# Delta-rule projections: the order of silu, padding, lengths and turned keys

### What is the reference?

```python
def l2_normalize(t):
    t32 = t.astype(jnp.float32)
    return (t32 * lax.rsqrt(jnp.sum(t32 * t32, axis=-1, keepdims=True) + NORM_EPS)).astype(t.dtype)
...
    def prep(cols, conv_fn):
        q, k, v, z, b_fwd, b_bwd, a_fwd, a_bwd = cols
        qkv = jax.nn.silu(conv_fn(jnp.concatenate([q, k, v], axis=-1), conv_w))
        q, k, v = jnp.split(qkv, 3, axis=-1)
        q = l2_normalize(to_heads(q, DN_HEADS)) * (DN_HEAD_DIM ** -0.5)
        k = l2_normalize(to_heads(k, DN_HEADS))
        v = to_heads(v, DN_HEADS)
```

### What does the change do?

Six things change, all in this stage. ScalarE makes silu ahead of the next padding copy from block 4 on (before: behind it, but for blocks 8 and 9). On TensorE the sums of squares 6 and 7 come ahead of the turn of block 8, product 11 follows the turn of block 9 at once, and the spreading of the inverse roots comes behind the last product, in six banks in place of two. VectorE applies all lengths behind the last convolution, keys first. The head gate's roots, inverses and outputs come behind the first padding copies and between the first convolutions, and its spread and the gates' sums change places. ScalarE's copies of the turned blocks 8, 9 and 10 are moved. The keys are turned head by head, each as soon as its length is applied, in banks by head; before, they were turned by token block after all lengths.

```diff
--- before.py
+++ after.py
@@ -2148,9 +2148,9 @@
 
     q_unit, s_unit, r_unit = rooted(8, 1, 1)
     k_unit, p_unit = few_roots(6)
-    lengths_of = [flat(dq[:, 2 * i:2 * i + 2, :]) for i in range(2)] + [dk[:, j, :] for j in range(4)]
-    length_columns = ([[4 * i + n for n in range(4)] for i in range(2)] +
-                      [[8 + 4 * n + j for n in range(NT)] for j in range(4)])
+    lengths_of = [dk[:, j, :] for j in range(4)] + [flat(dq[:, 2 * i:2 * i + 2, :]) for i in range(2)]
+    length_columns = ([[8 + 4 * n + j for n in range(NT)] for j in range(4)] +
+                      [[4 * i + n for n in range(4)] for i in range(2)])
 
     def squares_act(o):
         at = o * T if o < 4 else 4 * T + (o - 4) * TT
@@ -2179,17 +2179,21 @@
         dve.wait_ge(std_done, r_unit + 1)
         dve.reciprocal(root, root).then_inc(roots_known, 1)
 
+    def spread_bank(i):
+
+        return psum[(6, 7, 0, 1, 2, 3)[i]]
+
     def length_spread_pe(i):
         pe.wait_ge(roots_known, k_unit + 1)
         if i >= 2:
-            pe.wait_ge(l2_done, i - 1)
+            pe.wait_ge(dn_padded, 7 + i)
         for n, c in enumerate(length_columns[i]):
-            ins = mm(psum[6 + i % 2][:, n * P:(n + 1) * P], root[:, c:c + 1].broadcast_to([P, P]), ident)
+            ins = mm(spread_bank(i)[:, n * P:(n + 1) * P], root[:, c:c + 1].broadcast_to([P, P]), ident)
         ins.then_inc(roots_spread, 1)
 
     def lengths_dve(i):
         dve.wait_ge(roots_spread, p_unit + i + 1)
-        dve.scalar_tensor_tensor(lengths_of[i], lengths_of[i], P ** -0.5 if i < 2 else 1.0, psum[6 + i % 2], MUL,
+        dve.scalar_tensor_tensor(lengths_of[i], lengths_of[i], 1.0 if i < 4 else P ** -0.5, spread_bank(i), MUL,
                                  MUL).then_inc(l2_done, 1)
 
     def delta_inputs():
@@ -2223,27 +2227,24 @@
                 if o == 0:
                     hg_sums()
                 elif o == 1:
+                    gates_pe()
+                elif o == 2:
                     hg_spread()
-                elif o == 2:
-                    gates_pe()
                 if 3 <= o <= 8:
                     length_sums_pe(o - 3)
                 if o == 8:
                     pe.wait_ge(*dn_exp(1))
-                if o >= 9:
-                    turn_v(o - 1)
                 if o == 9:
                     length_sums_pe(6)
                     length_sums_pe(7)
-                elif o == 10:
-                    length_spread_pe(0)
-                    length_spread_pe(1)
-                elif o == 11:
-                    length_spread_pe(2)
-                    length_spread_pe(3)
-            turn_v(11)
+                if o in (9, 10):
+                    turn_v(o - 1)
+            for i in range(4):
+                length_spread_pe(i)
+            turn_v(10)
             length_spread_pe(4)
             length_spread_pe(5)
+            turn_v(11)
 
         def on_act():
             def padding(o):
@@ -2269,37 +2270,38 @@
             gates_begin_act()
             hg_squares()
             act.wait_ge(padded, 4)
-            hg_roots()
             padding(0)
             padding(1)
+            hg_roots()
             for o in range(DN_BLOCKS):
                 dst = parts(o)[2]
                 if o == 1:
                     gates_end_act()
                 act.wait_ge(dn_sum, o + 1)
-                if o + 2 < DN_BLOCKS and o not in (8, 9):
+                if o < 4:
                     padding(o + 2)
                 act.activation(dst, dst, ACT.Silu).then_inc(dn_silu, 1)
                 if o < 8:
                     squares_act(o)
-                if o == 8:
-                    length_roots_act()
-                if o >= 9:
-                    copying(o - 1)
-                if o in (8, 9):
+                if 4 <= o < DN_BLOCKS - 2:
+                    if o == 8:
+                        copying(8)
+                        length_roots_act()
                     padding(o + 2)
+                if o == 10:
+                    copying(9)
+                    copying(10)
             copying(11)
 
         def on_dve():
             gates_dve()
-            hg_invert()
-            hg_outputs()
             for o in range(DN_BLOCKS):
+                if o == 1:
+                    hg_invert()
+                elif o == 2:
+                    hg_outputs()
                 if o == 10:
                     length_roots_dve()
-                elif o == 11:
-                    lengths_dve(0)
-                    lengths_dve(1)
                 grid, line, dst = parts(o)
                 cw = cst("dn_conv")[:, 9 * o:9 * o + 9]
                 lat3 = (dst if o < 4 else dst[:, T:TT]).rearrange("p (r c) -> p r c", r=GR)
@@ -2324,7 +2326,7 @@
                                          ADD).then_inc(V.sem, V.one())
                 dve.wait_ge(V.sem, V.n)
                 dve.scalar_tensor_tensor(dst[:, 0:T], line[:, 2:2 + T], cw[:, 5:6], dst[:, 0:T], MUL, ADD).then_inc(dn_sum, 1)
-            for i in range(2, 6):
+            for i in range(6):
                 lengths_dve(i)
 
         on_pool()
@@ -2334,19 +2336,23 @@
 
     delta_inputs()
 
+    def key_bank(h):
+
+        return psum[(6, 7, 0, 1)[h]]
+
     def turn_keys():
         def on_pe():
-            pe.wait_ge(l2_done, 6)
-            pe.wait_ge(dv_copied, 4)
-            for n in range(NT):
-                for h in range(HH):
-                    ins = pe.transpose(psum[2 + n][:, h * P:(h + 1) * P], dk[:, h, n * P:(n + 1) * P], ident)
+            for h in range(HH):
+                pe.wait_ge(l2_done, h + 1)
+                for n in range(NT):
+                    ins = pe.transpose(key_bank(h)[:, n * P:(n + 1) * P], dk[:, h, n * P:(n + 1) * P], ident)
                 ins.then_inc(kn_turned, 1)
 
         def on_act():
-            for n in range(NT):
-                act.wait_ge(kn_turned, n + 1)
-                act.copy(kn[:, n, :], psum[2 + n]).then_inc(kn_copied, 1)
+            for h in range(HH):
+                act.wait_ge(kn_turned, h + 1)
+                act.copy(kn[:, :, h * P:(h + 1) * P],
+                         key_bank(h).rearrange("p (n c) -> p n c", n=NT)).then_inc(kn_copied, 1)
 
         on_pe()
         on_act()
```

### Where does the old version spend its time?

How to read it: one execution, slowest core, us unless ns; L and a number is a source line. 1 busy time by engine, 2 the same in 40 slices (tenths; PEclk the granted TensorE clock), 3 DMA queues, 4 the chain that set the end, 5 groups by cost and what they waited for, 6 DMA issues and landing times. The chain is left out here.

```text
span 1943.1 us, 23896 instructions
## 1 busy us (share of the span) xinstructions
PE 1787.5 (92%) x9782; PEld 1497.6 (77%) x9782; DVE 1210.5 (62%) x1872; ACT 593.1 (31%) x724; POOL 108.5 (6%) x252
## 2 busy tenths in 40 slices
PE   7999898999999999999997698798899899999996
PEld 2667587999888799989886564697898788778885
DVE  1465846999555498962125776566673454497884
ACT  1121223333100333335252222100001443367672
POOL 0210000111100000000003300000000000000000
PEclk9897999999899899998899988899899799999998
DMA  9762005888554567740041010000000453498891
GB/s 401 257 264 96 1 1 217 324 324 322 219 217 173 206 257 277 276 196 1 1 195 65 1 38 28 1 1 1 1 1 1 174 216 131 152 370 325 343 339 51
DMA packets 39553, 313.90 MB, mean 162 GB/s; under 512 B 4384, under 2 KB 4384, under 8 KB 20896
## 3 DMA queue, kind: packets, MB, share of 16 engines
q1 hardware_dynamic: 20736, 243.35, 32.1%
q0 software_dynamic: 18720, 69.21, 9.8%
HBM read 311.50 MB, written 1.05 MB: 161 GB/s over the span
## 5 line engine op out<-in xcount | busy, mean ns | idle before, releaser
L151 PE MATMUL bank<-arena,ring 128*128 128x256 f32 (+2 forms) x1520 | 388.2, 417 | 14.0 <-PEq L224 4.8
L151 PEld LDWEIGHTS bank<-arena,ring 128*128 128x128 f32 x1520 | 289.7, 197 | 100.2 <-issue 52.9
L151 PE MATMUL bank<-arena 128*128 128x128 f32 (+5 forms) x2132 | 294.8, 302 | 45.4 <-DVE arena L1954 12.2
L151 PEld LDWEIGHTS bank<-arena 128*128 128x128 f32 (+3 forms) x2132 | 258.8, 196 | 68.0 <-DVE arena L1921 16.0
L151 PE MATMUL bank<-ffn_in_parts,gate_up_high 128*128 128x512 f32 x704 | 248.4, 395 | 0.0
L2818 DVE TENSOR_TENSOR expert_low<-ring,expert_high 128x2048 fp32r<-128x2048 f32 x96 | 215.5, 2287 | 45.9 <-ACT expert_high L2814 45.9
L2814 ACT CAST expert_high<-ring 128x2048 fp32r<-128x2048 f32 x96 | 178.6, 1910 | 62.6 <-PE bank L151 58.5
L151 PE MATMUL bank<-ffn_in_parts,ring_low 128*128 128x256 f32 x704 | 197.4, 280 | 0.0
L452 DVE SCALAR_TENSOR_TENSOR arena<-arena,silu_c 128x1024 f32<-128x1024 f32 x126 | 156.2, 1279 | 6.1 <-DMA arena<-back 6.0
L151 PEld LDWEIGHTS bank<-ffn_in_parts,gate_up_high 128*128 128x128 f32 x704 | 132.2, 188 | 28.2 <-issue 0.5
L151 PE MATMUL bank<-expert_high,slot_tokens_high 128*128 128x512 f32 x320 | 129.6, 405 | 9.0 <-DVE x L2986 6.0
(11 more groups left out here) (313 smaller groups left out, 2386.2 us busy)
## 6 DMA issues: line engine op xcount, KB each, us to landing
ring<-stream SPq DMA_DIRECT2D x43, 3072.0 KB, 10.9
ring<-moe SPq DMA_DIRECT2D x96, 1024.0 KB, 5.1
arena<-back POOLq DMA_DIRECT2D x128, 512.0 KB, 5.1
par<-params SPq DMA_DIRECT2D x1, 2818.0 KB, 17.6
ring<-stream SPq DMA_DIRECT2D x1, 2048.0 KB, 25.2
x<-xin SPq DMA_DIRECT2D x1, 1024.0 KB, 5.2
arena<-ctx SPq DMA_DIRECT2D x1, 1024.0 KB, 7.3
arena<-ctx POOLq DMA_DIRECT2D x1, 1024.0 KB, 5.0
```

Source lines behind the costliest of these rows:

```text
L151: return pe.matmul(out_, lhsT, rhs, start=start, stop=stop, **kw)
```

### What were the times without the change?

| | before |
|---|---|
| median of 3 runs | 1947.69 us (1945.42 to 1948.63) |
| the profiled execution | 1945.1 us, its span 1943.1 us |
| TensorE busy | 1787.5 us (92%) |
| VectorE busy | 1210.5 us (62%) |
| ScalarE busy | 593.1 us (31%) |
| mean granted TensorE clock | 0.94 |
| the stage of the change, from its first product to the first matmul of the next stage | 1123.26 to 1237.73 us |
| products 4 to 9 in the trace | six of 7.1 us, starts at 1145.86, 1153.17, 1160.49, 1167.80, 1175.56, 1183.32 us |
| one convolution of 12 steps | 1191.20 to 1197.02 us |

### What happened to the run time?

Run time went down by 0.96%.

| | before | after |
|---|---|---|
| median | 1948.16 us (1945.42 to 1949.7, 4 runs) | 1927.67 us (1924.55 to 1932.27, 4 runs) |
| ratio | | 0.9904, 95% interval 0.9885 to 0.9923 |
| the profiled execution, its span | 1945.1, 1943.1 us | 1932.27, 1930.3 us |
| TensorE busy | 1787.5 us | 1785.6 us |
| start of the stage (first matmul of product 0) | 1123.30 us | 1130.71 us |

The stage alone accounts for 18.5 us. The profiled execution of after was the slowest of its four: its stage begins 7.4 us later than in the profile of before, in code that the change doesn't touch, so stages are compared by their length and not by where they end.

The account below looks back on a forecast made before the run. The prediction took TensorE to bound the stage's middle, waiting for ScalarE's silu after product 9. It summed 9.5 - 2.9 + 1.2 + 5.7 - 2 = 11.5 us won, forecasting 1936 us, from 1930 to 1942.

Parts of the forecast that it names:

- two terms for the clock: Delta projections: low clock after the wait for silu 9 costs product 11 2.9 us, and the next stage about 2 us.
- Product 10 follows product 9 at once and runs at full clock: After product 9: sums, then turn without a wait; product 10 from 1193 to 1200, product 11 near 1204, 9.5 us won.
- Silu of block 9 still stands behind the padding of block 10: Between products 10 and 11: the turn of block 9 waits for silu until 1202.9 us.
- That wait lowers the clock: Wait ahead of the turn of block 9: clock falls once more, product 11 takes about 9.9 us, 2.9 lost.
- The wait ahead of product 4 goes: Opening of the stage: 1.2 us won, since the first convolution no longer waits for the head gate.
- The end behind product 11: Stage's end: spreads under the convolution, keys turned by head beside the lengths; 11.4 us for 17.1, 5.7 won.
- The low clock reaches into the next stage: Next stage's opening: low clock from idle time before the last turn reaches there, about 2 us lost.
- The worst case: Product 11 all at half speed (7 us lost) and next stage's opening matmuls too (7 more): 1946 us, no gain.

### Why the prediction missed

The prediction was 1936 us with a range of 1930 to 1942; measured were 1927.67 us. The direction and the waits were read rightly, but two terms for the clock were wrong. The main cause of the gain is that TensorE's clock no longer falls at the end of the stage: with matmuls that nobody reads put into the waits of the kernel before, and nothing moved, the kernel became 10.3 us faster by the ratio (0.9947, 0.9926 to 0.9968; the whole change 18.7 us by the ratio) and the stage 10.0 us shorter, of 18.5 us that the whole change takes from the stage. The order of the work at full clock is worth the other 7.3 us behind product 4, and 1.2 us ahead of it.

Point by point, as the prediction summed it:

- Product 10 follows product 9 at once and runs at full clock. Right: the sums of squares begin without a wait and product 10 takes 7.03 us in place of 9.93. Product 11 was forecast to start 13.6 us behind the end of product 9 (9.5 us won); it starts 12.2 us behind it (1208.87 against 1196.65), 10.9 us won. Product 10 started 2.0 us behind product 9 and not 2.6, and product 11 started 0.49 us behind the start of its turn, for which the forecast had 1.1. With the waits of the kernel before filled this stretch takes 16.8 us in place of 23.1, so 6.4 of the 10.9 us are the clock and 4.5 the order.
- Silu of block 9 still stands behind the padding of block 10. Right: TensorE waits 2.68 us.
- That wait lowers the clock, so product 11 takes 9.9 us: 2.9 us lost. **This step failed.** Product 11 took 7.03 us at a granted clock of 1.00. The forecast took what one trace showed once, a wait of 2.68 us with a low clock behind it, for a rule. The same wait in the same sequence from product 9 to product 11 was followed by spreads of 3.41 us in one kernel (only the middle of the stage changed) and of 1.95 us in another (the new kernel with two spreads moved forward). So neither the length of a wait nor TensorE's work around it settles whether the clock falls.
- The wait ahead of product 4 goes: 1.2 us. Right: product 4 starts 21.4 us behind product 0, before 22.6.
- The end behind product 11 takes 11.4 us in place of 17.1: 5.7 won. It takes 10.8 us, 6.4 won. The mechanism was right as to the order: the spreads lie under the convolution, and the last turn waits only 1.54 us. But the order is worth 2.7 of the 6.4 us; the other 3.7 are the clock, since with the waits of the kernel before filled its old order takes 13.5 us for the end.
- The low clock reaches into the next stage: 2 us lost. **This failed too**, for the same reason. The clock stayed at 1.00 to 1240 us, and the next stage's first eight groups of matmuls take 7.2 us in both kernels.
- The worst case, with 14 us lost by the clock, was given as 1946 us; its terms (9.5 + 1.2 + 5.7 - 14 = 2.4 us won) give 1945.3.

The sum by the measured terms: 10.9 + 1.2 + 6.4, and nothing lost, is 18.5 us; forecast were 11.5. Of the 7.0 us between them the two clock terms are 4.9, and 2.1 are the two gains that were sized too small (1.4 and 0.7). The medians differ by 20.5 us, by the ratio it is 18.7; the 2 us between the sum and the medians lie within what executions of one kernel differ by (1924.55 to 1932.27 us for the new one).

Two runs that took one part of the change back show what a single short wait behind product 9 brings. With the turn of block 8 ahead of the sums again TensorE waits 1.26 us and the kernel is at 0.9952 (0.9935 to 0.9969) of the kernel before in place of 0.9904 (0.9885 to 0.9923), 9.3 us by the ratios. The stage in its profile shows 3.2 us of it, 1.3 for the wait and 1.8 for product 10 at 8.81 us; where the rest went isn't shown. With silu behind padding again for blocks 4 to 7 the sums wait 1.19 us, product 10 takes 8.73 us and the stage 3.0 us more; the kernel is at 0.9927 (0.9905 to 0.9948), which isn't clear of the new kernel.

Mean clocks of 0.939 to 0.943 in six executions of one program (the turn put first) show that the clock differs from execution to execution. The Trainium skill, "TensorE: Matmul & The Clock Gate", Part 1, says of the rise to full clock in sustained matmul work that its point shifts from run to run. The stage's product 0, the same code in all eight profiles of this case, agrees: in six the clock is low as it starts and comes up within it, not always at the same point, so that it took 5.87 to 6.28 us; in the other two, with the clock low for a part of it or not at all, it took 5.38 and 3.69 us. Each of the prediction's two clock terms should have been a chance and not a certainty, and the sum without them, 1931.3 us, should have lain well inside the range and not near its low end.

What stays open: why the clock held in one profile and fell in another behind the same wait of 2.68 us. It held in all four profiles of the new kernel and its variants (the turn put first, two spreads moved forward, silu behind padding) and fell in all three of the kernel before and of its variants with only the middle or only the end changed. Each kernel has one profile, so neither chance nor a cause in the order is shown. Nor was a version of the new kernel with its last two waits filled run, so it isn't shown how often its own clock falls.

### What carries over to other kernels?

Where TensorE comes out of a short wait at a low clock, price the wait with all the work that ran slow behind it: here waits of 2.5, 2.7 and 3.6 us, 8.7 in sum, were followed by matmuls that took 10 us longer than at full clock. Work without an open dependence (sums, spreads) belongs ahead of the instruction that waits, so that it fills the gap; with eight sums moved ahead of one turn the stage was 3.2 us shorter for a wait of 1.3. And put a number on the clock as a chance: a row of one trace says that the clock fell there once, and the range has to hold the case that it doesn't.

### What did the runs show of the hardware?

- A wait of 1.19 or 1.26 us of TensorE, in an otherwise dense stretch, was followed by a fall of the granted clock, to 0.51 and 0.50 in its lowest two microseconds (product 10 at 8.73 and 8.81 us in place of 7.03). A wait of 1.35 us was followed by none in the kernel before, and one of 2.68 us by none in the kernel after.
- The fall can come with TensorE busy again: 2.7 us behind the end of the wait of 1.26 us, with the turn and the sums between them at full clock (0.66 and 1.84 us). It can also come up to 1.2 us ahead of a wait's end, as ahead of the last turn in the kernel before.
- With matmuls on constants into an unread bank, 2.3 us of them in each of two gaps of 2.5 and 2.7 us, 1.0 in one of 1.35 and 3.2 in one of 3.55, the clock stayed at 1.00, and a kernel with more work was 10 us faster.
- The clock at the stage's entry differs from profile to profile too: product 0 took 3.69 us in the kernel with its waits filled and 5.38 to 6.28 us in the seven others, in the same code.
